# Layer norm: the column sums by one-column products over all eight tiles, squares in accumulator banks

### What does this kernel compute?

```python
def layer_norm(x, g, b):
    xf = x.astype(jnp.float32)
    mu = jnp.mean(xf, axis=-1, keepdims=True)
    var = jnp.mean(jnp.square(xf - mu), axis=-1, keepdims=True)
    return ((xf - mu) * lax.rsqrt(var + LN_EPS) * g.astype(jnp.float32) + b.astype(jnp.float32)).astype(x.dtype)
...
        h = layer_norm(DN_ALPHA * h + mix, ln_mix_g[i], ln_mix_b[i])
        ff = conv_ffn(h, ffn_up[i], ffn_conv_w[i], ffn_conv_b[i], ffn_down[i])
        h = layer_norm(DN_ALPHA * h + ff, ln_ffn_g[i], ln_ffn_b[i])
```

### What was edited?

`stat` no longer reads `gather`: it takes one-column products over all eight tiles `acc[:, n, :]` and over `gather2`, 18 products where there were 6. GpSimd adds only tiles 0 and 1, for the shift; its other additions and VectorE's addition of tail tiles to `gather` go. The squares are written to accumulator banks, not to `tmp`, and VectorE adds them from there. In the sections that don't begin their products early (all but SSD's) the shift's mean is taken and spread earlier in TensorE's program, and the order of shifts and squares follows. In SSD's crossing `stat` and `spread` stand six products later.

```diff
-                if self.shift and n == max(2, self.early + len(self.rows) // 2):
+                if self.shift and self.early and n == self.early + len(self.rows) // 2:
                     self.shift_sum(pe)
-                if self.shift and n == 3 and not self.early:
-                    self.shift_spread(pe)
...
+            if self.shift and not self.early and n == 2 and x0 == 0:
+                return lambda j: self.shift_sum(pe) if j == 5 else None
+            if self.shift and not self.early and n == 3 and x0 == 0:
+                return lambda j: self.shift_spread(pe) if j == 0 else None
...
+        def square_place(self, k):
+
+            return ps[:, ((0, 1) if self.parts > 1 else (2, 3) if self.early else (5, 6))[k % 2], :]
...
+            if self.early and k == 0:
+                act.wait_ge(s.acc_done, SEED + self.before + TB)
             act.wait_ge(s.sq_sum, SEED + self.g0 + k)
-            act.activation(tmp[:, 4 + k % 2, :], acc[:, n, :], ACT.Square).then_inc(s.acc_sq, 1)
+            act.activation(self.square_place(k), acc[:, n, :], ACT.Square).then_inc(s.acc_sq, 1)
...
-            dve.tensor_tensor(gather2, gather2, tmp[:, 4 + k % 2, :], ALU.add).then_inc(s.sq_sum, 1)
+            dve.tensor_tensor(gather2, gather2, self.square_place(k), ALU.add).then_inc(s.sq_sum, 1)
...
             low(2)
             low(3)
-            pool.wait_ge(s.cross_stat, self.v0["cross_stat"] + 1)
-            self.wait_shift(pool, 1)
-            pool.tensor_tensor(gather, acc[:, 0, :], acc[:, 1, :], ALU.add).then_inc(s.gathered, 1)
-            more(2, 2)
-            more(3, 3)
             for n in range(4, self.full):
                 low(n)
-                more(n, n)
...
+            if dense.early:
+                self.STAT, self.SPREAD = 11, 15
...
-        def tail_sum(self, dve, half, n):
-            super().tail_sum(dve, half, n)
-            if n < DT_ - 1:
-                k, cols = self.number(half, n), half_columns(half)
-                dve.wait_ge(s.gathered, self.f1 + half)
-                dve.tensor_tensor(gather[:, cols], gather[:, cols], acc[:, n, cols], ALU.add).then_inc(s.gathered, 1)
-
         def stat(self, pe, half):
 
             bank, n0 = self.bank[half, DT_ - 1], half * T // 2
-            pe.wait_ge(s.gathered, self.f1 + (half + 1) * (len(self.tail) - 1))
             pe.wait_ge(s.sq_sum, self.a0 + self.number(half, DT_ - 1) + 1)
-            for k, (src, to, new) in enumerate(((gather, 0, True), (acc[:, DT_ - 1, :], 0, False), (gather2, 2, True))):
+            parts = [(acc[:, n, :], 0) for n in range(DT_)] + [(gather2, 2)]
+            for k, (src, to) in enumerate(parts):
                 for b in range(2):
                     c = n0 + b * P
                     end = pe.matmul(ps[:, bank, n0 + to + b:n0 + to + b + 1], src[:, c:c + P], ones[:, 0:1],
-                                    start=k == 0 and b == 0, stop=k > 0, skip_group_check=True)
+                                    start=k == 0 and b == 0, stop=k > len(parts) - 3, skip_group_check=True)
             end.then_inc(s.cross_stat, 1)
```

More of the change, by code:

```diff
@@ L553, in program, with next_tally @@
     tallies = {}
+    def next_tally(name):
+        return tallies.get(name, 0)
     def tally(name, n):
@@ L575, in __init__ @@
             if self.shift:
-                self.f0, self.sh0 = tally("gathered", self.full + 2 * (tail - 1)), tally("shifted", DT_)
+                self.f0, self.sh0 = next_tally("gathered"), tally("shifted", DT_)
                 self.v0 = {x: tally(x, 3) for x in ("cross_stat", "cross_var", "cross_bc")}
@@ L603, in begin, with summed @@
             self.early, self.banks = count, banks
+        def summed(self):
+            return 1
         def bank_of(self, n):
@@ L648, in between @@
                 return lambda j: self.ready(pe, x0 + j)
-            if self.shift and n == self.early + max(1, len(self.rows)) > 1:
+            if self.shift and self.early and n == self.early + len(self.rows):
                 return lambda j: self.shift_spread(pe) if j == 2 else None
+            if self.shift and not self.early and n == 2 and x0 == 0:
+                return lambda j: self.shift_sum(pe) if j == 5 else None
+            if self.shift and not self.early and n == 3 and x0 == 0:
+                return lambda j: self.shift_spread(pe) if j == 0 else None
             return None
@@ L687, in shifts @@
         def shifts(self):
-            return (2, 3, 4, 5, 0, 1, 6, 7) if self.early else (2, 3, 0, 1, 4, 5, 6, 7)
+            return (2, 3, 4, 5, 0, 1, 6, 7) if self.early else (2, 0, 1, 3, 4, 5, 6, 7)
         def shift_tile(self, dve, n):
@@ L701, in square_order @@
         def square_order(self):
-            return [2, 3, 0, 1] + list(range(4, self.full))
+            return ([2, 3, 0, 1] if self.early else [2, 0, 1, 3]) + list(range(4, self.full))
+        def square_place(self, k):
+            return ps[:, ((0, 1) if self.parts > 1 else (2, 3) if self.early else (5, 6))[k % 2], :]
         def shifted_square(self, act, n):
@@ L729, in shifted_vector, with shifted_vector_early @@
             self.shift_mean(dve)
+            dve.wait_ge(s.gathered, self.f0 + 1)
+            if self.early:
+                return self.shifted_vector_early(dve)
+            self.shift_tile(dve, 2)
+            self.shifted_out(dve, 2)
+            for n in (0, 1, 3):
+                self.shift_tile(dve, n)
+            for n, done in ((4, 2), (5, 0), (6, 1)):
+                self.shift_tile(dve, n)
+                self.shifted_sum(dve, done)
+            self.shift_tile(dve, 7)
+            for n in range(3, self.full):
+                self.shifted_out(dve, n)
+                self.shifted_sum(dve, n)
+        def shifted_vector_early(self, dve):
             for n in (2, 3):
@@ L732, in shifted_vector @@
                 self.shifted_out(dve, n)
[L733 to L745, removed]
             for n in (4, 5):
@@ L761, in shifted_scalar @@
                 if n == 3:
-                    for m in (2, 3, 0, 1):
+                    for m in self.square_order()[:4]:
                         self.shifted_square(act, m)
@@ L770, in low @@
                 lo_after(pool, self.st, (n % self.tiles + 1) * self.parts - 1, n // self.tiles)
[L772 to L775, removed]
             low(0)
@@ L1182, in bank_free @@
             pe.wait_ge(s.acc_done, SEED + d.before + max(users, default=1))
+            if d.shift and d.parts == 1 and not d.early:
+                for k in range(d.full - 2, d.full):
+                    if self.bank[half, n] == 5 + k % 2:
+                        pe.wait_ge(s.sq_sum, SEED + d.g0 + k + 2)
         def head_products(self, pe, half):
@@ L1404, in __init__ @@
             self.n, self.l0 = tally("norm", 4 * DT_), tally("ln_small", 6)
-            self.f1 = dense.f0 + dense.full
+            self.f1 = dense.f0 + dense.summed()
+            if dense.early:
+                self.STAT, self.SPREAD = 11, 15
+            tally("gathered", dense.summed())
             self.h = 0 if last else self.then.h
```

### Where does the old version spend its time?

The page is one execution under the profiler, slowest core; times in us unless marked ns, Lnnn a source line. Parts: engine busy times, 40 slices in busy tenths (PEclk is TensorE's granted clock), DMA queues, the critical chain, the costliest instruction groups (busy, mean ns, idle before and its releaser), DMA issues.

```text
span 2692.8 us, 32522 instructions
## 1 busy us (share of the span) xinstructions
PE 2593.2 (96%) x13188; PEld 2187.5 (81%) x13188; DVE 1376.2 (51%) x2096; ACT 1092.2 (41%) x1885; POOL 1175.0 (44%) x634
## 2 busy tenths in 40 slices
PE   7999999999999999998999999899999899999997
PEld 5887988888889888896888887788888688888886
DVE  6775540523435505237574665661644574661654
ACT  5554531324225313324463554532434453542432
POOL 3333663444455644443334333544446214544443
PEclk9999999999999999998999999899999899999998
DMA  5222333332333333322223222223323112223332
GB/s 150 62 68 57 91 98 94 98 98 68 105 94 94 94 95 101 94 80 56 63 71 86 66 68 63 72 83 112 98 86 83 34 53 76 71 84 112 94 90 67
DMA packets 436005, 224.26 MB, mean 83 GB/s; under 512 B 14864, under 2 KB 433936, under 8 KB 435856
## 3 DMA queue, kind: packets, MB, share of 16 engines
q1 hardware_dynamic: 435856, 222.18, 29.0%
HBM read 219.01 MB, written 2.10 MB: 82 GB/s over the span
## 4 chain that ended last, share of the span: by engine, by line
PE 91%; DVE 5%; ACT 2%; POOL 1%; issue 1%; DMA 0%; SPq 0%; POOLq 0%; DVEq 0%; ACTq 0%
PE ps L520 28%; PE ps L522 28%; PE ps L521 28%; PE ps L2523 1%; PE ps L2509 1%; PE ps L1507 1%; PE ps L1428 1%; PE ps L2530 0%; PE ps L2511 0%; DMA xT<-in_xT 0%; ACT tmp L1664 0%; POOL sm L1821 0%; DVE acc L1486 0%; PE ps L2548 0%; DVE tmp L2766 0%
## 5 line engine op out<-in xcount | busy, mean ns | idle before, releaser
L494 POOL TENSOR_TENSOR wl<-stg,wh 128x1024 fp32r<-128x1024 f32 (+4 forms) x447 | 1003.7, 2252 | 1256.5 <-ACT wh L486 1249.8
L520 PE MATMUL ps<-hh,wh 128*128 128x512 f32 (+1 forms) x2308 | 868.7, 376 | 31.5 <-POOL wl L494 10.2
L522 PE MATMUL ps<-hh,wl 128*128 128x512 f32 (+1 forms) x2308 | 856.9, 371 | 0.0
L521 PE MATMUL ps<-hl,wh 128*128 128x512 f32 (+1 forms) x2308 | 856.3, 371 | 0.0
L486 ACT ACTIVATE wh<-stg 128x1024 fp32r<-128x1024 f32 (+4 forms) x447 | 435.6, 984 | 307.2 <-DMA stg<-in_mlp_w_down 109.2
L520 PEld LDWEIGHTS ps<-hh,wh 128*128 128x128 f32 x2308 | 436.8, 189 | 111.5 <-issue 17.2
L522 PEld LDWEIGHTS ps<-hh,wl 128*128 128x128 f32 x2308 | 436.4, 189 | 75.7
L521 PEld LDWEIGHTS ps<-hl,wh 128*128 128x128 f32 x2308 | 437.2, 189 | 72.3 <-issue 1.2
L520 PE MATMUL ps<-bh,wh 128*128 128x512 f32 (+1 forms) x1304 | 488.0, 374 | 2.4 <-DVE bl L1783 1.6
L522 PE MATMUL ps<-bh,wl 128*128 128x512 f32 (+1 forms) x1304 | 484.4, 371 | 0.0
L521 PE MATMUL ps<-bl,wh 128*128 128x512 f32 (+1 forms) x1304 | 484.3, 371 | 0.0
(11 more groups left out here) (305 smaller groups left out, 2734.3 us busy)
## 6 DMA issues: line engine op xcount, KB each, us to landing
stg<-in_ffn_up SPq DMA_DIRECT2D x88, 512.0 KB, 3.8
stg<-in_mlp_w_up SPq DMA_DIRECT2D x64, 512.0 KB, 4.0
stg<-in_mlp_w_down SPq DMA_DIRECT2D x64, 512.0 KB, 4.0
stg<-in_ssd_in_proj SPq DMA_DIRECT2D x48, 512.0 KB, 3.9
stg<-in_attn_w_qkv SPq DMA_DIRECT2D x24, 512.0 KB, 4.1
stg<-in_conv_w_in SPq DMA_DIRECT2D x24, 512.0 KB, 3.7
stg<-in_ffn_down SPq DMA_DIRECT2D x32, 384.0 KB, 3.3
stg<-in_ffn_down SPq DMA_DIRECT2D x32, 320.0 KB, 3.1
```

The costliest lines, as they stand in the source:

```text
L494: pool.tensor_tensor(wl[:, slab.slot, w], stg[:, slab.slot, w], wh[:, slab.slot, w].bitcast(F32), ALU.subtract).then_inc(s.lo_done, 1)
L520: pe.matmul(po, lh, rh, start=start, stop=False)
L521: pe.matmul(po, lh, rl, start=False, stop=False)
L522: return pe.matmul(po, ll, rh, start=False, stop=stop)
```

### What were the times without the change?

| | |
|---|---|
| time, median of 3 | 2695.4 us (2692.55 to 2701.34) |
| the profiled execution's own time, its span | 2694.61 us, 2692.8 us |
| PE busy | 2593.2 us, 96% of the span |
| DVE busy | 1376.2 us, 51% |
| ACT busy | 1092.2 us, 41% |
| POOL busy | 1175.0 us, 44% |
| mean granted clock | 0.979 |
| chain that ended last, by engine | PE 91%, DVE 5%, ACT 2%, POOL 1%, issue 1% |

### Did it help?

New time over old: 1.0087, so slower.

The changed kernel took 2720.69 us (median of 5 runs, 2716.09 to 2723.34), against 2695.4 us: ratio 1.0087, 95% interval [1.0072, 1.0101]. It is slower by 0.87%, some 23 us by this ratio (the two medians differ by 25 us), and outside the range that was forecast. Its profiled execution spans 2721.1 us.

What follows compares the result with a forecast made beforehand. TensorE was taken to bound the kernel; 5 (first feed-forward) + 7 (last norm) - 2 (latent attention) - 3 (SSD) gave plus 7 us, with 1 us more for the clock: 2703 us, range 2692 to 2716.

Steps and rivals of the forecast that it cites:

- Own time of the added products: All eight layer-norm reductions: 24 more instructions each cost about 2.5 us at full clock, 5.4 us at half clock.
- The last norm's loss: Last layer norm: nothing hides either reduction, the second stays at half clock; plus 2.5 and plus 5, say 7 us.
- The stalls: TensorE's waits before reductions: latent attention's 4.09 us should vanish; SSD's sums, after an 11.80 us stall, ready some 8 us earlier.
- its deductions: Latent attention: 2.5 us for its second reduction; SSD: longer reduction, GpSimd's weight splits, a new wait and fallen clock, leaving minus 3.
- The new wait that it named: SSD's crossing: behind the later spread, a wait for the first normalised tile takes part of the gain; not sized alone.
- The clock: Longer runs of one-column products could lower a full clock, adding 2 to 3 us a time; 1 us added in all.
- The net of the crossings: Four norms: first feed-forward plus 5, last plus 7, latent attention minus 2, SSD minus 3: plus 7 us, before clock.
- Latent attention's -2: Latent attention's crossing: about 4 us back from its stall, less 2.5 us for its second reduction; net minus 2.
- The way to the other side: SSD returns nearly its 11.8 us stall, last norm's second reduction at full clock: near 2686 us; chance of faster overall 0.14.

### Why was the prediction wrong?

The main cause of the loss: each of the eight layer-norm reductions grew from 12 to 36 one-column TensorE instructions, and these cost twice, by their own time and by TensorE's clock, which is at half behind the reductions. With the added products left out, everything else in the change made the kernel 13 us faster (2684.59 us, ratio 0.9952 [0.9935, 0.9970]). With 22 ordinary products (256 columns each) of the same length in place of the added ones of each reduction it took 2700.66 us (1.0010 [0.9999, 1.0021]), 16 us more. With the one-column products it took 2720.69 us (1.0087 [1.0072, 1.0101]), another 21 us, for their kind. -13 + 16 + 21 gives the 23 or so that were measured. The own time of the added instructions is 8 x 2.67 = 21 us; the ordinary products cost only 16 us since they also held the clock in places where it fell without them. Counted from the run without added products, then, 36 us were lost: 21 us are own time and some 15 us the clock's.

- **Own time of the added products: right.** The forecast was 2.5 us a reduction at full clock and 5.4 us at half. Measured: 3.92 us for 36 instructions where 12 took 1.25, so 2.67; and 7.83 against 2.71 us, so 5.12, in the last one. The last norm's loss, forecast as 7 us, was 8.3 us. One term was put at nothing without a reason: latent attention was charged with one of its two longer reductions, 2.5 us too little.
- **The stalls: right in kind, latent attention's low in size.** The forecast let latent attention's 4.09 us stall vanish and most of SSD's 11.80 us. They became none and 1.53 us. The forecast named GpSimd's additions as what VectorE waited for, and gave no reason for the slow adds of squares, about 2 us each in SSD's crossing; they fell to 0.69 us. The changed kernel's trace shows them at 0.69 us while GpSimd was busy beside them, so it is not only GpSimd's missing additions: one input now comes from accumulator memory. The Trainium skill (SBUF — State Buffer, the section on its two separate sides) says that a VectorE operation with two inputs in SBUF contends with a GpSimd operation that reads SBUF. The traces agree with it: with both inputs in SBUF an add of 256 columns took 2.55 us beside a weight split on GpSimd and 0.42 us with GpSimd idle, though no run here changed the place of the squares alone. Without the added products the two crossings gained 7.7 and 6.9 us, where the forecast had about 8 and 4 before its deductions. The new wait that it named, for the first normalised tile in SSD's crossing, was 2.64 us.
- **The clock: the step that failed.** The forecast said that longer runs of one-column products could also lower the clock, priced a fall at 2 to 3 us, and then added 1 us in all, as if it were an outside chance of one fall. Some 15 us were lost to it. In the traces the granted clock fell eight times in the four crossings of the changed kernel, three times with the added products left out and four times in the kernel before: about 3 us for each of the five more falls. The price was about right, the count was not. The first feed-forward's crossing shows it without any stall to confuse it. There the reduction ran its 3.93 us at granted clock 1.00, the ordinary products behind it 3.71 us at 0.55, and behind the second reduction 5.24 us at 0.50. The forecast had 5 us for this crossing, its own time alone; it lost 9.9 us, and with ordinary products in the same place 4.6 us.
- **Why it was underrated.** The rows that the forecast used show the clock falling where TensorE waits (0.57 in five microseconds in which it stood in SSD's crossing), and reductions of 12 instructions that took 1.25 us, the price at full clock. None shows a fall under work, and the forecast gave that only 1 us. The Trainium skill (TensorE: Matmul & The Clock Gate, the section on the HAM clock gate) tells of the clock by how busy TensorE has been, with idle gaps as what lowers it; this trace goes further than that, since TensorE was busy for all of the 3.93 us before the clock fell. By that reading alone the kernel would have ended near 2706 us: 2684.59 us without the added products, and 21 us for their own time.
- **The net of the crossings.** Forecast: +5 (first feed-forward), +7 (last), -2 (latent attention), -3 (SSD), +1 for the clock. Measured: +9.9, +8.3, +2.9, +1.7, and 0.5 elsewhere. In the two crossings that had stalls the half clock and the added time ate the whole gain: with ordinary products in place they still gained 1.8 and 4.7 us. Latent attention's -2 would have been about +1 with its first reduction charged too.
- **The way to the other side doesn't add up.** The forecast's rival had SSD's crossing give back its whole 11.8 us and the last norm lose 5 us, and ended near 2686 us. In the forecast's own terms that is 11.8 us in place of 3 and 5 us in place of 7, 11 us below 2703, so near 2692 us.

### What carries over to other kernels?

A one-column product is not a cheap way to add tiles on the engine that bounds the kernel: in this trace each of its two instructions comes with a load of 128 x 128 weights for one column and takes 0.11 us, and a row of 36 of them was followed by half clock although the engine was never idle. For each place with such a row this kernel lost some 2 us to the clock (15 us over eight) beside the 2.67 us of own time. Look at the granted clock behind the row, not only in it. The other half of this change, squares read from accumulator memory and no running sum on GpSimd, was worth 13 us by itself; a way to add the tiles that leaves TensorE's row short should keep it, though no run here tries one that adds all eight.

### What did the runs show of the hardware that was not expected?

- Busy is not enough: 3.93 us of one-column products with no gap between them were followed by half clock, 22 ordinary products of 256 columns and 12 one-column instructions at the same place by full clock. Whether the one column counts for this or the operand type (float32 against float32r), no run here shows.
- Ordinary products also held the clock where the kernel before lost it. In the first feed-forward's crossing it ran 3.3 us at 0.51 behind a wait of 1.94 us for the next section's input; with the 22 ordinary products ahead of it, the same wait (1.93 us) was followed by full clock. So a part of the 21 us between the two runs, about 5 us by the sums above, is a gain of the ordinary products and not a loss of the one-column ones. With the second reduction of the last norm it is seen too: 1.25 us for its 12 instructions in place of 2.71 us.
- With as many one-column products spread out between ordinary ones, four instructions after each three products of 256 columns, the kernel took 2705.04 us (1.0029 [1.0019, 1.0039]), no more than their own time above the run without them. Yet the clock fell to 0.58 behind the first reduction of that crossing, which follows directly on the spread products, and stayed at 1.00 behind the second, which has none near. What mix is enough stays open.
- The first 1650 us, which hold none of the changed code, took between 1653.6 and 1661.6 us in the six executions. A difference of a few microseconds between two single spans says little; the stretches, each cut at the same pieces, add up to the measured difference within about 1 us in four of the five comparisons.
